# Indexer and score operands stacked to 128 rows of high and low parts, and w_out by its two halves

### What is the reference?

```python
z = rmsnorm(x) @ w_in                   # q, k, v, qi, ki, wi, u, gv
q, k, qi, ki = rope(q), rope(k), rope(qi), rope(ki)
rel = relu(einsum('bthd,bsd->bths', qi, ki))          # indexer: 8 heads of 32
score = einsum('bths,bth->bts', rel, wi) * scale
top_val, top_idx = top_k(where(admissible, score, -inf), topk)
o = softmax(q @ k[top_idx].T / 8) @ v[top_idx]        # 8 heads of 64, 2 key heads
bmix = gelu(u) * (W_s @ rmsnorm(gelu(gv)) + b)        # spatial gating over chunks of 128
x = x + concat([o, bmix]) @ w_out                     # 1024 x 1024
x = x + relu(rmsnorm(x) @ w1)**2 @ w2                 # 1024 -> 4096 -> 1024
```

### What does the change do?

The indexer's queries are written twice side by side (`zq`, by ScalarE), rotated as 16 heads by GpSimd, and transposed, so that one head takes 64 rows of high parts and 64 of low parts in `qi`; the four copies of the indexer's keys in `ki` are high, low, high, low. One matmul of 128 rows then does a head, where three of 32 rows did. The attention keys are doubled the same way in `k2` (GpSimd) and held as high and low in `kT`, and the queries in `qT` as 64 rows high and 64 low; two matmuls of 128 rows do a head's scores, where three of 64 rows did. The transposed groups are 11 where there were 8 (42 transposes a layer where there were 28), with more copies and subtractions by ScalarE and VectorE. The two products of the low parts with each other are now in the sums too. The index pairs start at tick 22 instead of 19. The attention half of w_out becomes 16 units of 12 matmuls in the tick list: after the 16 units of the gating half come the eight of the first token half (288 tokens), which wait for the attention of all tiles but the last, and then the eight of the second half. The preparation of x for the feed-forward ("feed") is laid beside the last eight. Some buffers are aliased to make room, and the loads of the caches in the second layer wait for the end of the first. The core of the diff:

```diff
+    WOUT = [(1, j, half) for j in range(KT) for half in range(2)] + [(0, j, half) for half in range(2) for j in range(KT)]
+    NWO = len(WOUT)
...
     G_Q, G_WB = 4 * (POS[(Q0, 0)] - NT), 4 * NB
-    G_END = G_WB + 2 * NWB
-    G_LAST = G_END + 40
...
     ITEM_AT = [ready_q(0) + 8 + (5 * i) // 2 for i in range(NI)]
-    TR_AT = [15, 15, 16, 16, 26, 27, 28, 29]
-    INDEX_AT = [19 + 2 * p for p in range(NX)]
+    TR_AT = [16, 16, 17, 17, 19, 19, 30, 31, 39, 40, 42]
+    KI_TR, QI_TR, SP_TR, K_TR = range(0, 2), range(2, 6), range(6, 8), range(8, 11)
+    INDEX_AT = [22 + 2 * p for p in range(NX)]
...
-        at(DVE_AT, G_WB + 2 * w + 2, "wb_add", w)
+    for w, (_, j, half) in enumerate(WOUT):
+        at(DVE_AT, G_WB + 2 * w + 2, "wo_add", w)
+        if w >= NWO - KT:
+            at(ACT_AT, G_WB + 2 * w + 3, "feed", j)
+            at(DVE_AT, G_WB + 2 * w + 4, "feed", j)
+            if j % 2:
+                at(ACT_AT, G_WB + 2 * w + 4, "split", S_FFN + j // 2)
+                at(DVE_AT, G_WB + 2 * w + 5, "split", S_FFN + j // 2)
...
+        kT = sb("kT", [P, NKV, 2, SEQ], F32R)
+        kTs = sb("kTs", [P, 2, NKV, PAST + DEC], F32R)
+        qT = sb("qT", [P, 2, PAIRS, 2, P], F32R)
...
+        TR_BANK = [6, 7, 4, 5, 6, 7, 6, 7, 6, 7, 6]
+        HIGH_TR = [n for n in range(len(TR_AT)) if n not in SP_TR]
+        LOWER, UPPER = slice(0, P // 2), slice(P // 2, P)
+        def tr_high_parts(n):
+            if n in KI_TR:
+                return [((ki, kis)[n][:, :], slice(0, P))]
+            if n in QI_TR:
+                h = 2 * (n - QI_TR[0])
+                return [(qi[LOWER, h, :], LOWER), (qi[UPPER, h + 1, :], UPPER)]
+            if n < K_TR[-1]:
+                return [(kT[:, n - K_TR[0], 0, :], slice(0, P))]
+            return [(kTs[:, 0, :, :].rearrange("p a n -> p (a n)"), slice(0, P))]
+        def tr_low_parts(n):
+            if n in KI_TR:
+                k = (ki, kis)[n]
+                return [(k[b:b + ID, :], slice(b, b + ID), k[b:b + ID, :]) for b in (ID, 3 * ID)]
+            if n in QI_TR:
+                h = 2 * (n - QI_TR[0])
+                return [(qi[UPPER, h, :], LOWER, qi[LOWER, h, :]), (qi[LOWER, h + 1, :], UPPER, qi[UPPER, h + 1, :])]
+            if n < K_TR[-1]:
+                return [(kT[:, n - K_TR[0], 1, :], slice(0, P), kT[:, n - K_TR[0], 0, :])]
+            lo, hi = (kTs[:, e, :, :].rearrange("p a n -> p (a n)") for e in (1, 0))
+            return [(lo, slice(0, P), hi)]
...
+            def twice(out, src, width):
+                for h in range(NKV):
+                    for c in range(2):
+                        last = g.tensor_copy(out[..., (2 * h + c) * width:(2 * h + c + 1) * width],
+                                             src[..., h * width:(h + 1) * width])
+                return last
...
                 for rows, ts in parts:
-                    link(rope_z(Z_QI, NIH + 1, ID, RI, rows, ts, 4 * RH))
+                    rope_of(zq, 2 * NIH, ID, RI, rows, ts, 4 * RH)
+                    link(rope_of(z[:, :, Z_KI:Z_KI + ID], 1, ID, RI, rows, ts, 4 * RH, 2 * NIH * 2 * RI))
+                pool.wait_ge(small_in, 16 * 5 * (l + 1))
...
                     act.wait_ge(proj_done, NU * l + u + 1)
                     rows = ROWS[t]
                     src = bank[t if c == QI else (u - NT) % 2][0:rows, 0:CW]
-                    if c == QI or c == KV:
-                        dst, func = z[0:rows, t, (Z_QI if c == QI else Z_K):(Z_QI if c == QI else Z_K) + CW], ACT.Copy
+                    if c == QI:
+                        dst, func = zq[0:rows, t, :].rearrange("p (h o d) -> p h o d", h=NIH, o=2), ACT.Copy
+                        src = src.rearrange("p (h o d) -> p h o d", h=NIH, o=1).broadcast_to([rows, NIH, 2, ID])
+                    elif c == KV:
...
+                                            bank[7][half, 0:4 * ROWS[t]].rearrange("p (k n) -> p k n", k=4), ACT.Copy)
+                    last.then_inc(last_high, 1)
                 def o_high(a):
...
-                        hi, lo, w = tr_parts[n]
-                        dve.wait_ge(tr_hi, 6 * l + n + 1)
-                        v.tensor_tensor(lo, src[:, 0:w], hi.bitcast(F32), ALU.subtract).then_inc(tr_evac, 1)
+                    if n not in SP_TR:
+                        dve.wait_ge(tr_hi, len(HIGH_TR) * l + HIGH_TR.index(n) + 1)
+                        for lo, rows, hi in tr_low_parts(n):
+                            last = v.tensor_tensor(lo, src[rows, 0:lo.shape[1]], hi.bitcast(F32), ALU.subtract)
+                        last.then_inc(tr_evac, 1)
                         return
-                    k = 4 * (n - 6)
+                    k = 4 * (n - SP_TR[0])
                     v.tensor_copy(w_spT[:, k:k + 4, :], src.rearrange("p (g n) -> p g n", g=4)).then_inc(tr_evac, 1)
...
                 def q_low(a):
                     rows = ROWS[TILE_ORDER[a]]
-                    last_low("q_tr", a, qTh[:, a % 2, :, 0:rows], qTl[:, a % 2, :, 0:rows])
+                    high_copied("q_tr", a)
+                    for e, (hi, lo) in enumerate(((LOWER, UPPER), (UPPER, LOWER))):
+                        last = v.tensor_tensor(qT[lo, a % 2, :, e, 0:rows],
+                                               bank[7][hi, 0:4 * rows].rearrange("p (k n) -> p k n", k=4),
+                                               qT[hi, a % 2, :, e, 0:rows].bitcast(F32), ALU.subtract)
+                    last.then_inc(last_free, 1)
...
+                def wo_add(w):
+                    _, j, half = WOUT[w]
+                    dve.wait_ge(wo_done, NWO * l + w + 1)
                     v.tensor_tensor(x[:, j, HALVES[half]], x[:, j, HALVES[half]], bank[(NB + w) % 2][:, 0:HALF], ALU.add)\
-                        .then_inc(wb_added, 1)
+                        .then_inc(wo_added, 1)
...
+                def wo_tick(g):
                     w, part = divmod(g - G_WB, 2)
-                    j, half = divmod(w, 2)
-                    if w == 0 and part == 0:
-                        pe.wait_ge(gate_lo, NT * (l + 1))
-                    if part == 0 and w < 2:
-                        pe.wait_ge(proj_evac, NU * l + NU - 1 + w)
-                    elif part == 0:
-                        pe.wait_ge(wb_added, NWB * l + w - 1)
-                    wh, wl = (b.rearrange("p (k n) -> p k n", k=KH)[:, :, (j % 2) * P:(j % 2 + 1) * P] for b in slot(S_OUT + j // 2))
+                    h, j, half = WOUT[w]
+                    if part == 0:
+                        if w == 0:
+                            pe.wait_ge(gate_lo, NT * (l + 1))
+                        if (h, j) == (0, 0):
+                            pe.wait_ge(last_free, N7 * l + (N7 if half else turn("o_tr", NT - 2) + 1))
+                        if w < 2:
+                            pe.wait_ge(proj_evac, NU * l + NU - 1 + w)
+                        else:
+                            pe.wait_ge(wo_added, NWO * l + w - 1)
+                    wh, wl = (b.rearrange("p (k n) -> p k n", k=KH)[:, :, (j % 2) * P:(j % 2 + 1) * P]
+                              for b in slot((S_OUT if h else S_WA) + j // 2))
                     for k in (2 * part, 2 * part + 1):
                         for m, (b, a) in enumerate(((wh, vh), (wh, vl), (wl, vh))):
-                            last = mm(bank[(NB + w) % 2][:, 0:HALF], b[:, k, :], a[:, KH + k, HALVES[half]],
+                            last = mm(bank[(NB + w) % 2][:, 0:HALF], b[:, k, :], a[:, KH * h + k, HALVES[half]],
                                       start=k == 0 and m == 0, stop=k == KH - 1 and m == 2)
                     if part == 1:
-                        last.then_inc(wb_done, 1)
+                        last.then_inc(wo_done, 1)
...
-                tr_src = [[ki4[:, t, :] for t in range(NPT)],
-                          [cache_ki4[:, :, :].rearrange("p a d -> p (a d)"), ki4[0:DEC, SMP, :]]]
-                tr_src += [[zz(t, Z_QI + b * P, Z_QI + (b + 1) * P) for t in list(range(1, NPT)) + [SMP]] for b in range(2)]
-                tr_src += [[zz(t, Z_K, Z_K + DKV) for t in range(NPT)],
-                           [cache_k[:, :], zz(SMP, Z_K, Z_K + DKV)]]
+                keys = range(NPT)
+                tr_src = [[ki4[:, t, :] for t in keys], [cache_ki4[:, :], ki4[0:DEC, SMP, :]]]
+                tr_src += [[zq[0:ROWS[t], t, b * P:(b + 1) * P] for t in range(1, NT)] for b in range(NIH // 2)]
                 tr_src += [[w_sp[:, 4 * n + g, :] for g in range(4)] for n in range(2)]
+                tr_src += [[k2[:, t, e * P:(e + 1) * P] for t in keys] for e in range(NKV)]
+                tr_src += [[src for e in range(NKV) for src in
+                            (cache_k2[:, e * P:(e + 1) * P], k2[0:DEC, SMP, e * P:(e + 1) * P])]]
...
-                    for a, k in ((qih, kh), (qil, kh), (qih, kl)):
-                        for e in range(2):
-                            b = ID * ((h0 + e) % 4)
```

(96 more changed lines are left out.)

126 lines of the change are left out of this document (57 added, 69 removed).

### What did one profiled run look like?

The page is one execution under the profiler, slowest core; times in us unless marked ns, Lnnn a source line. Parts: engine busy times, 40 slices in busy tenths (PEclk is TensorE's granted clock), DMA queues, the critical chain, the costliest instruction groups (busy, mean ns, idle before and its releaser), DMA issues.

```text
span 1390.0 us, 24195 instructions
## 1 busy us (share of the span) xinstructions
PE 1348.2 (97%) x10369; PEld 1309.2 (94%) x10369; DVE 723.6 (52%) x1290; ACT 493.2 (35%) x856; POOL 116.4 (8%) x163
## 2 busy tenths in 40 slices
PE   5999999899999999999999999989999999999997
PEld 4989988899999999999998998889999999999997
DVE  5379864374444434344636887436544443444453
ACT  6353355343123123133335526434321321412322
POOL 4201200120000000000221031003000000000011
PEclk8999999999999999999999999999999999999999
DMA  6113121122323222232331321112232323232221
GB/s 195 33 60 85 32 71 37 32 76 79 89 76 92 77 84 83 83 86 77 82 102 31 85 62 36 57 31 62 81 87 76 91 76 88 80 87 81 77 61 68
DMA packets 169258, 102.48 MB, mean 74 GB/s; under 512 B 6920, under 2 KB 167616, under 8 KB 169152
## 3 DMA queue, kind: packets, MB, share of 16 engines
q1 hardware_dynamic: 169152, 100.94, 25.3%
HBM read 96.98 MB, written 3.95 MB: 73 GB/s over the span
## 4 chain that ended last, share of the span: by engine, by line
PE 88%; DVE 9%; ACT 2%; issue 1%; DMA 0%; POOL 0%; SPq 0%; ACTq 0%
PE pair L1367 60%; PE pair L1119 11%; PE pair L1146 4%; PE pair L1287 3%; DVE score L870 2%; DVE m L868 2%; DVE ring_lo L772 2%; PE pair L1253 2%; PE pair L1193 1%; PE pair L1266 1%; PE pair L1212 1%; DVE xl L777 1%; PE pair L1218 1%; PE pair L1312 1%; ACT ring_hi L573 1%; DVE x L1032 1%
## 5 line engine op out<-in xcount | busy, mean ns | idle before, releaser
L573 ACT ACTIVATE ring_hi<-ring_raw 128x1024 fp32r<-128x1024 f32 x176 | 184.0, 1050 | 249.9 <-PE pair L1367 248.7
L1367 PE MATMUL pair<-vh,ring_hi 128*128 128x288 f32 x1152 | 249.9, 299 | 3.0 <-DVE vl L920 3.0
L772 DVE TENSOR_TENSOR ring_lo<-ring_raw,ring_hi 128x1024 fp32r<-128x1024 f32 x176 | 227.9, 1299 | 47.6 <-ACT ring_hi L573 40.2
L1367 PE MATMUL pair<-vl,ring_hi 128*128 128x288 f32 x1152 | 249.3, 298 | 0.0
L1367 PE MATMUL pair<-vh,ring_lo 128*128 128x288 f32 x1152 | 249.2, 298 | 0.0
L1367 PE MATMUL pair<-xh,ring_hi 128*128 128x288 f32 x1024 | 220.8, 297 | 2.4 <-DVE xl L777 2.4
L1367 PE MATMUL pair<-xl,ring_hi 128*128 128x288 f32 x1024 | 220.2, 296 | 0.0
L1367 PE MATMUL pair<-xh,ring_lo 128*128 128x288 f32 x1024 | 220.1, 296 | 0.0
L1119 PE MATMUL pair<-ring_hi,xh 128*128 128x256 f32 (+1 forms) x640 | 188.4, 294 | 10.5 <-DVE xl L777 10.5
L1367 PEld LDWEIGHTS pair<-vh,ring_hi 128*128 128x128 f32 x1152 | 186.6, 190 | 3.6 <-issue 3.6
L1367 PEld LDWEIGHTS pair<-vl,ring_hi 128*128 128x128 f32 x1152 | 186.6, 190 | 0.0
(11 more groups left out here) (182 smaller groups left out, 1555.3 us busy)
## 6 DMA issues: line engine op xcount, KB each, us to landing
ring_raw<-in_w_ff SPq DMA_DIRECT2D x128, 512.0 KB, 4.0
ring_raw<-in_w_in SPq DMA_DIRECT2D x32, 512.0 KB, 3.9
ring_raw<-in_w_out SPq DMA_DIRECT2D x16, 512.0 KB, 3.4
late<-in_x_prompt SPq DMA_DIRECT2D x4, 512.0 KB, 5.4
out_y_prompt<-late SPq DMA_DIRECT2D x4, 512.0 KB, 2.9
w_sp<-in_w_spatial SPq DMA_DIRECT2D x2, 512.0 KB, 4.4
gate_bc<-in_gate_norm SPq DMA_DIRECT2D x2, 256.0 KB, 4.9
out_k_prompt<-z SPq DMA_DIRECT2D x2, 256.0 KB, 4.5
```

The costliest lines, as they stand in the source:

```text
L573: s.activation(ring_hi[:, n % NSLOT, :], ring_raw[:, n % NRAW, :], ACT.Copy).then_inc(hi_ready, 1)
L772: v.tensor_tensor(ring_lo[:, n % NSLOT, :], ring_raw[:, n % NRAW, :], ring_hi[:, n % NSLOT, :].bitcast(F32), ALU.subtract).then_inc(lo_rea ...
L1367: last = mm(bank[2 * (u % 4) + half][:, 0:HALF], w[:, k, :], a[:, k, HALVES[half]], start=k == 0 and m == 0, stop=k == nk - 1 and m == 2)
```

### How fast was the old version?

| | |
|---|---|
| time, median of 3 runs | 1394.25 us (1392.78 to 1394.46) |
| time of the profiled execution | 1391.85 us |
| its span | 1390.0 us |
| mean granted TensorE clock | 0.989 of full speed |
| PE busy (matmul) | 1348.2 us, 97% |
| DVE busy | 723.6 us, 52% |
| ACT busy | 493.2 us, 35% |
| POOL busy | 116.4 us, 8% |
| chain that ended last | PE 88%, DVE 9%, ACT 2%, issue 1% |
| 64 feed-forward units and attention half of w_out (PE L1367) | 60% of the chain |
| projection (PE L1119) | 11% of the chain |

### What was predicted before the run?

TensorE was taken to bound the kernel almost everywhere; index 2, scores 1 and end of attention 7 us sum to 10 us a layer, 20 us in two layers: 1374 us, 8 times in 10 between 1364 and 1385 us.

### Faster or slower?

New time over old: 0.9971, so close to no change.

| | before | after |
|---|---|---|
| time, median of 6 runs | 1393.62 us | 1389.24 us |
| span of the profiled execution | 1390.0 us | 1389.0 us |
| mean granted TensorE clock | 0.989 | 0.983 |
| PE busy | 1348.2 us | 1336.8 us |
| DVE busy | 723.6 us | 744.7 us |

The ratio is 0.9971, with a 95% interval of 0.9958 to 0.9983: faster by 4 us, where 20 us were forecast. The profiled execution of the changed kernel (1390.84 us) was the longest of its six.

The account below looks back on a forecast made before the run.

Parts of the forecast that it names:

- w_out's attention half by token halves: End of attention: first token half's matmuls fill TensorE's gap behind the last tile's chain; 7 us a layer won.
- both go: End of attention: some 4 us of TensorE waits and 2.5 us lost to the lower clock afterwards both disappear.
- the wait before the feed-forward: Start of the feed-forward: TensorE's wait of about 1 us should shrink, counted within the 7 us a layer.
- The sum: Whole kernel: 2 (index) + 1 (scores) + 7 (end of attention) = 10 us a layer, 20 us in two layers.
- The index and the scores: Stacked matmuls: index products save 4 to 5 us a layer, 2 kept; scores about 1 us a layer.
- the 1 us a layer that the forecast expected at the shorter keys: Attention scores: full-height matmuls no cheaper at 512 keys, but about 1 us a layer may come for short keys.
- The strongest way to the other side: Index delayed, score overlap lost: 5 and 4 us a layer against 7 gained, 1398 us; chance of slower 0.04.

### Why the gain was a fifth of the forecast

**The main cause.** The part of the change that was to give the most, w_out's attention half by token halves, made the kernel slower: alone it measured 1401.10 us against 1392.64 us before, 4.2 us a layer lost where 7 us a layer were forecast as won. The stacked operands alone measured 1380.59 us, 12.1 us faster. The whole change, at 1389.24 us, is about the sum of the two.

**The step that failed** was: with the first token half's matmuls laid into the gap behind the last tile's attention, "both go", the wait and the lower clock, and the wait before the feed-forward shrinks. The gap did close. But it was filled with half of the matmuls that used to stand beside the feeds. The feeds prepare x for the feed-forward: for each of its eight row blocks VectorE has to add w_out's product into x, compute the low part (xl) and do half of a weight split. Before, 24 matmuls of w_out ran beside each block, 3.2 us, and covered it but for a wait of 1.19 us at the end. Now the last eight units have 12 matmuls each, 1.6 us, and VectorE needed 6.3 us for two of them. TensorE waited 2.4, 1.3 and 4.4 us in the second layer's stretch, so the wait before the feed-forward, which was to shrink from about 1 us, grew to 4.4. After it the clock was at its lower level (0.50 granted) as it had been before behind the wait at the end of the attention: the 96 matmuls that follow took 15.5 us, and 15.3 us before, so that cost stayed too. The sum counted TensorE's idle time as a thing to fill, and did not ask what filled it had been covering until then.

Two things made VectorE so slow there, and runs show both:

- The order of its queue. xl of a block stood directly behind this block's addition, so it waited 0.84 us for ScalarE's high part, and the next addition, which released TensorE, stood behind it. Before, xl stood one block later. With xl one place later the kernel took 1379.90 us, 9.3 us less than the change. With all eight xl behind the last addition it took 1381.08 us.
- GpSimd. An xl that starts while GpSimd adds squares takes 1.6 to 2.0 us instead of 0.81. With the order mended and nearly all of that sum left out, xl took 0.81 us once the first was through, and the kernel 1371.72 us, 8 us less again. Part of this is the clock, which stayed at 1.00 in the feed-forward's first matmuls.

The Trainium skill has this in SBUF — State Buffer, section "SBUF: two separate sides": VectorE with two inputs in SBUF and GpSimd reading SBUF take a shared pair of ports as a lock, and the later of the two waits for the other to end. The traces agree: in the changed kernel GpSimd's addition runs from 942.37 to 944.01 us, and the xl that starts at 942.68, 1.33 us before it ends, takes 1.94 us, 1.13 us more than 0.81:

```profile
942.37 1.64 POOL L519 TENSOR_TENSOR ssacc<-ssacc,late 128x576 f32<-128x576 f32 x1 [0.69 <-ACT late L645]
942.68 1.94 DVE L840 SCALAR_TENSOR_TENSOR xl<-x,gcol,xh 128x576 fp32r<-128x576 f32 x1
```

In the kernel before one xl took 1.91 us as well, and with 3.2 us of matmuls per block it held nothing back: VectorE was idle for 0.54 us right behind it.

A third thing stands in the code and the traces, and no run isolates it. The change also made the feed-forward's first unit wait for the last of all additions, where before it took the blocks one by one. The longest wait, 4.4 us in each layer, is this one. When it began, at about 953.2 us, xl was ready for six of the eight blocks (the sixth ended at 952.97 us), enough for 36 matmuls or 4.8 us. So a slow VectorE decided when the last addition came, and this condition made TensorE stand idle until then instead of working on the blocks that were ready. How much of the 8.5 us that the w_out part lost alone the condition alone cost is not shown; by these rows, as an estimate, up to the 4.4 us of the wait in each layer. It also stands in the kernels with xl one place later (3.2 us) and with GpSimd's sum left out (2.15 us).

With the order mended, the w_out part is worth about nothing (1379.90 us with it, 1380.59 us without), not 14 us. Spreading the first four feeds apart in that kernel measured 1378.50 us, within the uncertainty of that, so when the first feeds come is not what holds the rest back.

**The index and the scores, forecast at 3 us a layer, gave 6.** The index products were priced right: 0.47 us forecast and measured for a pair of 512 keys, and 16 pairs of the second layer took 5.4 us instead of 10.3, where 4 to 5 us a layer were forecast. A score item of 512 keys was forecast at 0.94 us and took 0.93, no less than the 0.90 us before, when two half-height matmuls overlapped: a pair of them started every 0.23 us. But the 1 us a layer that the forecast expected at the shorter keys did not come from the products: the 20 score items of the second layer took 12.7 us after and about 12 us before. What the forecast left out stands in the rows behind them: twelve projection matmuls took 1.61 us behind a 32-row product and 1.41 us behind a 128-row one, and twelve w_out matmuls 1.79 and 1.60 us behind the scores. About 0.2 us at 36 places is 7 us a layer by estimate (16 index pairs and 20 score items), partly given back by waits that the stacking adds on TensorE: 1.1 us for GpSimd's wider rotation, 0.9 us for the queries' low parts, and 2.0 us for those of the first scores where there were 1.1 us. The Trainium skill, in TensorEngine Tiling (Array Packing), section "Key Properties", says that changing the tiling mode drains TensorE. The 0.2 us at each change of row count agree with it. No run changed the row count alone, but the kernel with only the w_out part changed, whose scores aren't stacked, has both cases: twelve of these matmuls took 1.79 us behind scores and 1.60 us behind transposes of 128 rows.

**The strongest way to the other side** was seen in the wrong place. It had VectorE's and GpSimd's added work delay the index, and full-height scores lose their overlap. The first cost some 3 us of waits a layer, against the 12.1 us that the stacking alone won in two layers, and the second less than 1 us. It was VectorE that took back most of the gain, but in the feeds.

**What stays open.** No run took out the wait of the feed-forward's first unit for the last addition. How the rest of the stretch would run without GpSimd's sum in the original order was not tried, nor was a smaller share of w_out moved into the gap.

### What carries over to other kernels?

Before moving TensorE's work into a gap, look at what the other engines do beside it now: the work covers something where it stands, and per-block cover (here 3.2 us of matmuls for about 2.5 us of VectorE) is what has to survive the move. Look too at what the first piece behind the move waits for: a start that took its inputs one by one should not come to wait for all of them. In an in-order queue, an operation that frees the busiest engine must not stand behind one that waits for a third engine; keep the lag of one block that pipelines them. And price a product with few rows by the whole distance to the next block, not by its own matmuls, since here about 0.2 us for the switch of row count was paid behind it.

### What did the runs show of the hardware?

- Changing between 32-row or 64-row and 128-row matmuls cost about 0.2 us for each such block: 1.61 against 1.41 us for twelve 256-column matmuls, 1.79 against 1.60 us for twelve of 288 columns.
- A VectorE operation on 128 x 576 with two inputs in SBUF took 0.81 us alone and up to 2.0 us when it started during GpSimd's addition of the same size, and the weight split up to 2.3 us instead of 1.2. In the other direction GpSimd's addition took up to 2.30 us.
- A wait of 4.4 us or of 3.2 us on TensorE was followed by the lower level of its clock: the 96 matmuls behind took 15.5 and 14.4 us, against 13.0 us in the kernel in which the wait was 2.15 us and the clock stayed at 1.00. The wait of 2.4 us inside w_out was also followed by a low stretch: 0.52 granted from 946.0 to 949.4 us.
